# Output projection of the mixer as seven block products in 28 streamed steps

**Trace summary.** The page is one execution under the profiler, slowest core; times in us unless marked ns, Lnnn a source line. Parts: engine busy times, 40 slices in busy tenths (PEclk is TensorE's granted clock), DMA queues, the critical chain, the costliest instruction groups (busy, mean ns, idle before and its releaser), DMA issues.

```text
span 1448.9 us, 19226 instructions
## 1 busy us (share of the span) xinstructions
PE 1427.7 (99%) x7129; PEld 1174.7 (81%) x7129; DVE 977.9 (67%) x1393; ACT 627.5 (43%) x1183; POOL 488.0 (34%) x388
## 2 busy tenths in 40 slices
PE   8999999999999999999999999999999999999997
PEld 5778888887678788888888788888888888888886
DVE  7745595646877645327566887776777776796767
ACT  6545343526877542117443533332333222444445
POOL 5743233330111001006001854444444453354402
PEclk9999999999999999999999999999999999999999
DMA  8255263455332145214112213332333334883333
GB/s 212 62 116 127 51 152 74 80 106 178 103 102 93 47 148 207 68 44 133 43 45 110 80 59 110 109 109 84 106 109 109 110 109 180 300 291 102 93 102 146
DMA packets 104951, 166.88 MB, mean 115 GB/s; under 512 B 7277, under 2 KB 63105, under 8 KB 103450
## 3 DMA queue, kind: packets, MB, share of 16 engines
q1 hardware_dynamic: 98072, 145.55, 33.6%
q0 software_dynamic: 3200, 11.57, 2.3%
q10 hardware_dynamic: 3586, 8.52, 1.5%
HBM read 123.32 MB, written 42.30 MB: 114 GB/s over the span
## 4 chain that ended last, share of the span: by engine, by line
PE 89%; ACT 3%; DVE 3%; POOL 2%; issue 1%; DMA 0%; DVEq 0%; SPq 0%; ACTq 0%; POOLq 0%
PE ps L2147 27%; PE ps L2149 27%; PE ps L2148 27%; PE ps L2350 2%; PE ps L2359 2%; ACT prob L1219 1%; ACT prob_t L1210 1%; PE ps L2388 1%; PE ps L2389 1%; PE ps L2154 1%; PE ps L2218 1%; DVE prob L1750 0%; PE ps L2525 0%; DMA x_t<-in_x 0%; POOL tok_f L859 0%
## 5 line engine op out<-in xcount | busy, mean ns | idle before, releaser
L2147 PE MATMUL ps<-t_lo,s_hi 128*128 128x512 f32 x308 | 119.9, 389 | 0.1
L2148 PE MATMUL ps<-t_hi,s_hi 128*128 128x512 f32 x308 | 119.8, 389 | 0.0
L2149 PE MATMUL ps<-t_hi,s_lo 128*128 128x512 f32 x308 | 119.8, 389 | 0.0
L2147 PE MATMUL ps<-h_lo_T,w_hi 128*128 128x512 f32 x256 | 100.6, 393 | 1.3 <-ACT u_t L1129 1.0
L1393 ACT ACTIVATE s_hi<-w_raw 128x512 fp32r<-128x512 f32 x77 | 48.7, 632 | 118.1 <-PE ps L2149 87.5
L2149 PE MATMUL ps<-h_hi_T,w_lo 128*128 128x512 f32 x256 | 99.7, 390 | 0.0
L2148 PE MATMUL ps<-h_hi_T,w_hi 128*128 128x512 f32 x256 | 99.6, 389 | 0.0
L1478 DVE TENSOR_TENSOR s_lo<-w_raw,s_hi 128x512 fp32r<-128x512 f32 x77 | 64.0, 831 | 52.6 <-ACT s_hi L1393 52.6
L1409 ACT ACTIVATE p_sb<-ps 128x512 f32<-128x512 f32 x22 | 13.0, 598 | 186.3 <-PE ps L2149 186.3
L813 POOL TENSOR_TENSOR w_lo<-w_raw,w_hi 128x1024 fp32r<-128x1024 f32 x11 | 28.0, 2547 | 187.8 <-ACT w_hi L1038 187.8
L2147 PE MATMUL ps<-hf_lo_T,w_hi 128*128 128x512 f32 x212 | 82.5, 389 | 0.0
(11 more groups left out here) (381 smaller groups left out, 4248.7 us busy)
## 6 DMA issues: line engine op xcount, KB each, us to landing
w_raw<-hs_dram SPq DMA_DIRECT2D x77, 256.0 KB, 2.7
raw_p<-in_w_ffn_in SPq DMA_DIRECT2D x22, 512.0 KB, 4.6
w_raw<-in_w_ffn_in SPq DMA_DIRECT2D x22, 512.0 KB, 4.2
hs_dram<-h_sum SPq DMA_DIRECT2D x11, 1024.0 KB, 9.0
hs_dram<-hq SPq DMA_DIRECT2D x11, 768.0 KB, 7.1
wq_B<-in_w_ffn_out SPq DMA_DIRECT2D x8, 1024.0 KB, 7.7
raw_f<-in_w_in SPq DMA_DIRECT2D x14, 512.0 KB, 7.0
gate_dram<-c_st SPq DMA_DIRECT2D x28, 256.0 KB, 2.1
```

The costliest lines, as they stand in the source:

```text
L2147: nc.tensor.matmul(dst, w_h, x_l, start=start, stop=False, skip_group_check=onto)
L2148: nc.tensor.matmul(dst, w_h, x_h, start=False, stop=False, skip_group_check=onto)
L2149: return nc.tensor.matmul(dst, w_l, x_h, start=False, stop=stop, skip_group_check=onto)
```

**Starting point.**

- time, median of 3 runs: 1450.49 us (1450.46 to 1450.8)
- time of the profiled execution: 1450.74 us
- its span: 1448.9 us
- PE busy: 1427.7 us (99%)
- DVE busy: 977.9 us (67%)
- ACT busy: 627.5 us (43%)
- POOL busy: 488.0 us (34%)
- chain that ended last: PE 89%, ACT 3%, DVE 3%, POOL 2%

**Reference program.**

```python
gates = jax.nn.sigmoid(g_logit + b_gate[l])
g_pool, g_fox = gates[..., :D], gates[..., D:]
x = x + (g_pool * y_pool + g_fox * y_fox) @ w_out[l]       # the projection of this case, 1024x1024x1024
hx = rmsnorm(x, norm_x_g[l])
mem_n = rmsnorm(mem, norm_mem_g[l])                        # mem: 256 tokens
x = x + memory_cross_attention(hx, mem_n, w_xq[l], w_xkv[l], w_xo[l])
...                                                        # SwiGLU FFN, final norm
```

**Patch.** The 1024x1024x1024 product is cut into 2x2 blocks of 512 and formed by seven block products (W1 to W7) in place of eight. Each block product has four steps over its 512 inner rows; a step holds four token tiles x three matmuls of 512 columns. The activations are now the side that is loaded as weights, and both operands of a step, 512 wide each, are split into one of the three weight slots: two ScalarE roundings and two VectorE subtractions for a step. GpSimd makes sums of z blocks (z_s1 to z_s4) and of w_out blocks, 32 operations of 512 columns, the latter in place in the buffers that the four w_out blocks were loaded into. W1 + W6 (+ W5 + W3) accumulate in banks 0 to 3, and after each of them VectorE adds the banks into the blocks of xr that want that running sum; W7, W4 and W2 use banks 4 to 7. There are 32 additions into xr in place of 16, each 512 wide. The memory tiles are transposed after step 17, and their split stands at step 20. z_hi and z_lo go away, mem_in and junk_x move.

```diff
+STEPS_W = 28
+W1, W7, W6, W4, W5, W2, W3 = range(7)
+W_ADDS = ([(W1, 4 + t, 0) for t in range(4)] + [(W7, t, n) for n in range(2) for t in range(4)] + [(W6, t, 0) for t in range(4)]
+          + [(W4, t, 0) for t in range(4)] + [(W5, t, 1) for t in range(4)] + [(W2, 4 + t, 0) for t in range(4)]
+          + [(W3, 4 + t, 1) for t in range(4)])
+W_FREE = {W6: 4, W4: 12, W5: 16, W2: 20, W3: 24}
+W_DONE = {t: 21 + t if t < 4 else 25 + t for t in range(T)}
+ADDS_AT = {6: (0, 1), 7: (2, 3), 10: (4, 5, 6), 11: (7, 8, 9), 12: (10, 11), 14: (12, 13), 15: (14, 15), 18: (16, 17, 18, 19),
+           22: (20, 21), 23: (22, 23), 26: (24, 25), 27: (26, 27)}
...
+        def z_op(i, k):
+
+            low, high = half_of(0), half_of(1)
+            if i in (W1, W4, W2):
+                return gf[k][:, high] if i == W1 else gf[4 + k][:, low] if i == W4 else gf[4 + k][:, high]
+            return {W7: z_s3, W6: z_s2, W5: z_s1, W3: z_s4}[i][:, k, :]
+
+        def w_op(i, k):
+            return wo[{W1: "B11", W7: "B12", W6: "B12", W4: "B11", W5: "B12", W2: "B21", W3: "B22"}[i]][:, k, :]
...
         # SyncE: the four w_out blocks in four transfers, at the end of the attention
+                if u == PAIRS * T:
+                    sp.wait_ge(pt_done, groups_before(PAIRS * T))
+                    for q, (r, n) in (("B11", (0, 0)), ("B22", (1, 1)), ("B12", (0, 1)), ("B21", (1, 0))):
+                        sp.dma_start(wo[q][:], w_out[half_of(r), half_of(n)].rearrange("(k p) n -> p k n", p=P)).then_inc(wo_in, 16)
...
         # GpSimd
+            for k in range(4):
+                pool.wait_ge(z_sum, k + 1)
+                nc.gpsimd.tensor_tensor(z_s3[:, k, :], gf[k][:, high], gf[k][:, low], ALU.subtract).then_inc(wo_sum, 1)
+            pool.wait_ge(wo_in, 64)
+            for k in range(4):
+                nc.gpsimd.tensor_tensor(wo["B12"][:, k, :], wo["B22"][:, k, :], wo["B12"][:, k, :], ALU.subtract).then_inc(wo_sum, 1)
             pool.wait_ge(w_used, C_WO)
             for t in range(T):
                 pool.dma_start(xr[:, t, :], x2[tile_of(t), :]).then_inc(xr_loaded, 16)
-            pool.wait_ge(z_lo_ready, KD)
+            for k in range(4):
+                pool.wait_ge(z_sum, 4 + k + 1)
+                nc.gpsimd.tensor_tensor(z_s1[:, k, :], gf[k][:, low], gf[4 + k][:, low], ALU.add).then_inc(wo_sum, 1)
+                pool.wait_ge(wo_sum, S1_AT + 2 * k + 1)
+                nc.gpsimd.tensor_tensor(z_s2[:, k, :], z_s1[:, k, :], gf[k][:, high], ALU.subtract).then_inc(wo_sum, 1)
             for t in range(2):
                 pool.dma_start(mem_in[:, t, :], mem2[tile_of(t), :]).then_inc(mem_loaded, 16)
...
             load_gain(norm_mem_g)
+            for k in range(4):
+                pool.wait_ge(lo_ready, C_WO + 4 * W7 + k + 1)
+                nc.gpsimd.tensor_tensor(wo["B12"][:, k, :], wo["B12"][:, k, :], wo["B11"][:, k, :], ALU.add).then_inc(wo_sum, 1)
+            for k in range(4):
+                pool.wait_ge(wo_sum, T2_AT + k + 1)
+                nc.gpsimd.tensor_tensor(wo["B11"][:, k, :], wo["B12"][:, k, :], wo["B21"][:, k, :], ALU.subtract).then_inc(wo_sum, 1)
+            for k in range(4):
+                pool.wait_ge(lo_ready, C_WO + 4 * W6 + k + 1)
+                nc.gpsimd.tensor_tensor(wo["B12"][:, k, :], wo["B22"][:, k, :], wo["B12"][:, k, :], ALU.subtract).then_inc(wo_sum, 1)
             for n in range(N_MEM, N_CROSS):
                 rstd_of(n)
+            for k in range(4):
+                nc.gpsimd.tensor_tensor(z_s4[:, k, :], gf[4 + k][:, high], z_s2[:, k, :], ALU.subtract).then_inc(wo_sum, 1)
...
         # ScalarE
+            def step_hi(n):
+
+                i, k = divmod(n, 4)
+                hi = w_hi[(C_WO + n) % SLOTS]
+                act.wait_ge(w_used, C_WO + n - SLOTS + 1)
+                if i in (W1, W4, W2):
+                    act.wait_ge(z_sum, k + 1 if i == W1 else 4 + k + 1)
+                else:
+                    act.wait_ge(wo_sum, {W7: S3_AT + k, W6: S1_AT + 2 * k + 1, W5: S1_AT + 2 * k, W3: S4_AT + k}[i] + 1)
+                nc.scalar.activation(hi[:, half_of(0)], z_op(i, k), ACT.Copy)
+                if i in (W1, W2, W3):
+                    act.wait_ge(wo_in, 64)
+                else:
+                    act.wait_ge(wo_sum, {W7: T3_AT, W6: T2_AT, W4: T4_AT, W5: T1_AT}[i] + k + 1)
+                nc.scalar.activation(hi[:, half_of(1)], w_op(i, k), ACT.Copy).then_inc(hi_ready, 1)
+
+            split_hi(C_FO + 3)
+            for n in range(STEPS_W):
+                step_hi(n)
+                if n == 10:
+                    act.wait_ge(mem_loaded, 32)
+                    act.wait_ge(w_used, C_WO)
+                    for t in range(2):
+                        square(N_MEM + t, mem_in[:, t, :], xn_m[:, t, :])
+                if n == 20:
+                    for t in range(2):
+                        xt_hi_of(XT_MEM + t, 4 + 2 * t, mt_hi[:, :, tile_of(t)])
+                if 24 <= n < 27:
+                    square_residual(n - 24, N_CROSS, W_DONE[n - 24], junk_x[:])
...
         # VectorE (step 0 to 2 stand between the gating of the last z tiles)
+            def step_lo(n):
+
+                i, k = divmod(n, 4)
+                hi, lo = w_hi[(C_WO + n) % SLOTS], w_lo[(C_WO + n) % SLOTS]
+                dve.wait_ge(hi_ready, C_WO + n + 1)
+                nc.vector.tensor_tensor(lo[:, half_of(0)], z_op(i, k), hi[:, half_of(0)].bitcast(FP32), ALU.subtract)
+                minus_hi(lo[:, half_of(1)], w_op(i, k), hi[:, half_of(1)], lo_ready)
...
+            def w_out_add(e):
+
+                i, t, n = W_ADDS[e]
+                dve.wait_ge(w_used, C_WO + 4 * (i + 1))
+                before = [f for f in range(e) if W_ADDS[f][1:] == (t, n)]
+                if before:
+                    dve.wait_ge(xr_added, before[-1] + 1)
+                else:
+                    dve.wait_ge(xr_loaded, 16 * T)
+                out, bank = xr[:, t, half_of(n)], ps[:, 4 * (i % 2) + t % 4, :]
+                nc.vector.tensor_tensor(out, out, bank, ALU.subtract if i == W4 else ALU.add).then_inc(xr_added, 1)
+
+            for n in range(3, STEPS_W):
+                step_lo(n)
+                if n == 13:
                     for t in range(2):
                         normalise(N_MEM + t, xn_m[:, t, :], mem_in[:, t, :], 1, xn_ready)
+                for e in ADDS_AT.get(n, ()):
+                    w_out_add(e)
+                if n == 20:
                     for t in range(2):
+                        xt_lo_of(XT_MEM + t, 4 + 2 * t, mt_hi[:, :, tile_of(t)], mt_lo[:, :, tile_of(t)])
+            split_lo(C_XK)
+            for e in range(28, W_ADDED):
+                w_out_add(e)
+            split_lo(C_XK + 1)
...
         # TensorE
+            for n in range(STEPS_W):
+                i, k = divmod(n, 4)
+                if k == 0:
+                    if i < 2:
+                        pe.wait_ge(y_gated, 6 if i == 0 else 8)
+                    else:
+                        pe.wait_ge(xr_added, W_FREE[i])
+                    if i == W2:
+                        pe.wait_ge(xt_lo, XT_MEM + 2)
+                pe.wait_ge(lo_ready, C_WO + n + 1)
+                hi, lo = w_hi[(C_WO + n) % SLOTS], w_lo[(C_WO + n) % SLOTS]
+                onto = i in (W6, W5, W3)
+                for t in range(4):
+                    last = mm3(ps[:, 4 * (i % 2) + t, :], hi[:, tile_of(t)], lo[:, tile_of(t)], hi[:, half_of(1)], lo[:, half_of(1)],
+                               k == 0 and not onto, k == 3, onto)
+                last.then_inc(w_used, 1)
+                if n == 17:
+                    for t in range(2):
+                        pe.wait_ge(xn_ready, N_MEM + t + 1)
+                        pe.wait_ge(xr_added, W_FREE[W2])
+                        transpose_tile(xn_m[:, t, :], 4 + 2 * t, xt_done)
...
                 if s < XH:
-                    pe.wait_ge(xr_added, T + s // 2 + 1)
+                    pe.wait_ge(xr_added, W_DONE[4 + s // 2])
```

More of the change, by code:

```diff
@@ L58 @@
 C_WO = C_FO + 4
-C_XK = C_WO + 8
+STEPS_W = 28
+C_XK = C_WO + STEPS_W
 C_XV = C_XK + 4
@@ L68 @@
 XO_ORDER = [(t, n) for half in range(2) for n in range(2) for t in range(4 * half, 4 * half + 4)]
-XO_ADDED = {tn: 2 * T + i + 1 for i, tn in enumerate(XO_ORDER)}
-XO_OUT = {tn: 2 * (T - 1) + i + 1 for i, tn in enumerate(XO_ORDER)}
+W_ADDED = 32
+XO_ADDED = {tn: W_ADDED + i + 1 for i, tn in enumerate(XO_ORDER)}
+XO_OUT = {tn: i + 1 for i, tn in enumerate(XO_ORDER)}
 N_X, N_MEM, N_CROSS, N_FFN, N_OUT = 0, T, T + 2, 2 * T + 2, 3 * T + 2
@@ L83 @@
 LEAD = 7
+W1, W7, W6, W4, W5, W2, W3 = range(7)
[6 more added lines that the diff above has]
+           22: (20, 21), 23: (22, 23), 26: (24, 25), 27: (26, 27)}
+S3_AT, T3_AT, S1_AT, T2_AT, T4_AT, T1_AT, S4_AT = 0, 4, 8, 16, 20, 24, 28
 S_AT = (0, 5, 3, 4, 1, 6, 2)
@@ L323, in build @@
         o_lo = [place(f"o_lo{p}", kb + 4, [P, S], F32R) for p, kb in enumerate(o_kb)]
-        z_hi = place("z_hi", 96, [P, KD, S], F32R)
```

(75 more changed lines are left out.)

**Effect.** The kernel now needs 0.63% more time.

The kernel takes 1459.59 us (median of 4 runs, 1458.64 to 1462.19) against 1450.64 us before (median of 4 runs): ratio 1.0063, 95% interval 1.0052 to 1.0075. It is slower by about 9 us, with 48 matmuls fewer. The profiled execution of the kernel after is the longest of its four, 1462.19 us, with a span of 1460.3 us.

The account below looks back on a forecast made before the run. TensorE was taken to bound the stretch, with added work beside it: -10.9 us for removed matmuls + 5.4 us of losses (about 3, 1, and 1 to 1.5) = -5.5 us, so 1445.0 us, range 1440.0 to 1450.5.

Parts of the forecast that it names:

- The gain on TensorE: In the output projection, 48 of 384 matmuls removed from TensorE's path at 0.227 us each: 10.9 us less.
- VectorE's time: In the 28 steps, subtractions at 0.76 to 0.83 us, additions 22 us, memory tiles 5 us: 70 to 73 against 76 us.
- The waits in the steps: TensorE's losses within the 28 steps: 1 us in the earlier steps and about 3 us around the memory tiles' normalisation.
- The first term: In the earlier steps of the new stage, 1 us lost by TensorE.
- The second: About 3 us lost where the memory tiles' rstd stands behind twelve GpSimd sums and VectorE's normalisation stands at step 13.
- GpSimd's sums themselves: In the new stage, 32 sums of 1.3 to 1.7 us, about 48 us in one serial chain on GpSimd.
- The end of the stage: After the last step, 1 to 1.5 us lost because four last additions begin only then.
- The way to the other side: GpSimd at 1.7 us a sum and VectorE at 0.83 us limit; TensorE loses 14 us, 1453.5 us; chance of slower 0.06.

**Why the prediction was wrong.**

It forecast 1445.0 us, in a range of 1440.0 to 1450.5 us, with 0.84 for faster; measured were 1459.6 us against 1450.6 us.

**Main cause.** VectorE's subtraction of two SBUF operands and GpSimd's sums of two SBUF operands do not run at the same time. In the new stage 56 such subtractions meet 32 such sums. A subtraction takes 0.68 us alone and 1.77 us where it has to wait for a sum, once 6.75 us; the 56 took 58.2 us instead of 38.5 us. Other VectorE operations with two SBUF operands were held too: one gating of a z tile took 3.37 us instead of 1.22 us, and two normalisations 2.31 us each instead of 1.28 us. The sums suffered as well: 17 of the 32 took over 1.5 us, most of these 1.6 to 1.8 us, where an undisturbed one took 1.26 to 1.29 us. With the sums narrowed to 8 columns (and the output no longer the layer's) the kernel took 1443.2 us, and with memsets of the sums' undisturbed length, which read nothing, 1443.6 us. So about 16 us of the 1459.6 us are this exclusion, and without it the change would have gained 7 to 8 us. It works in two ways. VectorE's own operations last longer; and the sums do, so that GpSimd's chain comes late: memsets at the pace of the disturbed sums, 1.7 us each, left every subtraction at 0.69 us and still took 1452.0 us, 8.8 us more than narrow sums. The two costs overlap, so the 8.8 us are not a share of the 16: in the kernel after, the held subtractions had already made TensorE late before it came to need the end of the chain, and its wait there was 1.9 us. The Trainium skill, SBUF — State Buffer, section "SBUF: two separate sides", says that the port pair shared by the two engines is an exclusive lock, taken by a VectorE operation with two SBUF inputs only against a GpSimd operation that reads SBUF, and that the other engine fully blocks. The traces agree: 1.77 us with sums, 0.69 us beside memsets, and 0.68 us for additions with one operand in PSUM.

**The gain on TensorE: right.** The prediction took 10.9 us off for 48 matmuls at 0.227 us. With the sums out of the way the 28 steps took 77.7 us from the first matmul's start to the last one's, where the 384 matmuls had taken 88.6 us: 10.9 us less.

**VectorE's time: the step that failed.** The prediction priced a subtraction at 0.76 to 0.83 us, the mean of such ones in other stages of the kernel before, arrived at 70 to 73 us of work against 76 us of TensorE, and judged that this fits. The means were mixtures of short subtractions, 0.69 us, and long ones, up to 1.78 us, and the groups chosen had few long ones: 14 of 77 and 7 of 64 took over 1 us. In the new stage VectorE is busy without a break from 570 to 620 us and GpSimd for 7.5 to 10 us of each 10 up to 600 us; 14 of the 56 took over 1 us, one of them 6.75 us, and the mean was 1.04 us. That price already stood in the trace of the kernel before, in another group of the same subtraction, taken while GpSimd made its sums for the FFN (18 of these 53 took over 1 us):

```profile
L1478 DVE TENSOR_TENSOR w_lo<-w_sum,w_hi 128x512 fp32r<-128x512 f32 x53 | 53.1, 1035 | 0.7
```

At 1.04 us the same sum of VectorE's work comes to 85 us (58 + 22 + 5) against the 76 us of TensorE and no longer fits. The minimum, median and maximum of a tile's row showed the two values as well, before the change was made. The steps that TensorE waited for followed this pace: four times in a row they began 3.3 to 3.5 us apart, where twelve matmuls need 2.7 us. In such a step VectorE made two subtractions that each waited for a sum, or one that waited, one that did not and two additions.

**The waits in the steps.** Forecast were 1 us of waiting in the earlier steps and 3 us at the normalisation of the memory tiles. The first term is the one that was mis-sized: measured were 9.4 us in the earlier steps, 2.2 us behind the 3.37 us gating and the two held subtractions after it, 1.6 us in four pieces, and 5.5 us behind the 6.75 us subtraction that outlasted five sums in a row. The second was nearer: 1.9 us near 615 us, where two normalisations took 2.31 us each instead of 1.28 us. GpSimd's sums themselves were priced nearly right, about 48 us against 50.3 us measured; what was missing is that they and VectorE's operations on two SBUF operands do not overlap. With the chain at its undisturbed length, 1.3 us a sum, there was no wait at the normalisation at all; with every sum at about 1.7 us it was there, 4.8 us.

**The clock.** The prediction had no term for it. The granted clock was 0.66 in the stretch 590 to 600 us and 0.91 in 600 to 620 us, in two pieces of half clock (1.2 GHz, 6.8 and 3.4 us long), each begun while TensorE was waiting for VectorE or had just done so. The matmuls in them started 0.43 us apart instead of 0.23 us, which comes to 4.2 us. Waits of 12.4 us (gaps between matmul starts less 0.227 us) and these 4.2 us make 16.6 of the 16.9 us by which the stage exceeded that with narrow sums.

**The end of the stage.** Forecast were 1 to 1.5 us for the last additions; measured were 0.9 us there. Not forecast was a wait of 1.7 us for the first normalised tile of the cross attention, just behind it. It stood in four of five variants of the kernel, and where the sums were narrow or memsets the stretch from the first key product to the first query product took 30.9 us against 29.0 us before. These 1.9 us, the 0.9 us and the 10.9 us gained give -8.1 us, near the -7.5 us measured with narrow sums. Why that tile comes later was not tried.

**The way to the other side.** The prediction gave 0.06 to slower and named as the strongest way there the streams of GpSimd and VectorE as the limit, at 1.7 us a sum and 0.83 us a subtraction: 14 us lost, 1453.5 us. It named the right two engines, but each at its own pace and without the exclusion; the loss was 19.9 us (9.0 + 10.9).

**Two changes that gained nothing.** With the 32 additions narrowed, VectorE had some 17 us less to do, and the kernel still took 1458.5 us: some additions from PSUM run while a sum shuts a subtraction out, so 2.3 us of the time came back as longer subtractions, and most of the rest became idle time of VectorE. And with the sums of two products taken in turn, the 6.75 us subtraction and the half clock behind it were gone, but the 56 subtractions still took 57.3 us in all and the kernel 1459.1 us.

**What to carry to other kernels.**

Before work is moved to GpSimd, see what VectorE does at that time: where both read their operands from SBUF (and VectorE two of them), count their times as a sum and not side by side. Price such an operation from a stage in which the other engine is as busy as it will be in the new one; if several groups of the same operation stand in the trace, the cheapest are not the safe choice. Take a price from the minimum, median and maximum of a row and not from its mean when it comes from a stage with another overlap; two values there are a sign of such a collision. When one wait stands out, take out its cause and look at the sum of the busy times as well, since the loss may only move.

**What the runs showed of the hardware.**

- A VectorE subtraction of two SBUF operands (128x512, float32) took 0.68 us alone, 1.77 us behind one GpSimd sum, and 6.75 us behind five that followed each other without a gap: it got no turn between them. How the next turn is given was not tried; in other places of the same trace the two engines took turns.
- An operation with one operand in PSUM (0.68 us) did not wait for GpSimd's sums, and GpSimd's memsets (0.53 us for 128x512) did not delay a subtraction of two SBUF operands (0.69 us).
- ScalarE's roundings of the same tiles took 0.61 to 0.64 us throughout the stage, with real sums, narrow ones or memsets on GpSimd.
